# Folding the pooling map into the pooled columns of the input projection on chip

## The diff under test

The 128x128 map of a group is multiplied into the weight columns that make xp. As pooling acts along positions and the map along channels, the two can change places. The host passes these columns transposed (wxp); a new step fold makes the product in eight matmuls of 128x128 for each group into two PSUM banks, and ScalarE copies it as bf16 to the slot of Win from which step B and its halo step read. Step mix is gone: the product with scale and gate follows the pooling in step B, from an fp32 tile in SBUF. In block 0 the first two transposes of block 1 move behind A of group 3. The number of bytes loaded is the same; each third weight load is split in two.

```diff
-            st += halo + [("A", k, 0)] + nxt(("sq", 0), ("sq", 1)) * (k > 0) + prv0(("mix", 3))
-            st += ([("B", -1, 0)] if k == 0 else []) + [("B", k, 0)]
-            st += prv(("out", 0)) + [("mix", k, 0)] + nxt(("var", 0)) * (k > 0) + prv(("pvar", 0)) + [("conv", k, 0)]
+            st += halo + [("A", k, 0)] + nxt(("sq", 0), ("sq", 1)) * (k > 0)
+            st += ([("fold", 0, 0), ("B", -1, 0)] if k == 0 else []) + [("B", k, 0)]
+            st += prv(("out", 0)) + nxt(("var", 0)) * (k > 0) + prv(("pvar", 0)) + [("conv", k, 0)]
...
-            st += ([("A", -1, 1)] if k == 0 else []) + [("A", k, 1)]
+            st += ([("fold", 0, 1), ("A", -1, 1)] if k == 0 else []) + [("A", k, 1)]
...
-            st += ([("A", -1, 2)] if k == 0 else []) + [("A", k, 2)]
-            st += [("mix", k, 1)] + nxt(("var", 1)) * (k > 0)
+            st += ([("fold", 0, 2), ("A", -1, 2)] if k == 0 else []) + [("A", k, 2)]
+            st += nxt(("var", 1)) * (k > 0)
...
-            st += nxt(("var", 1), ("tr", 0), ("tr", 1)) * (k == 0)
-            st += ([("A", -1, 3)] if k == 0 else []) + [("A", k, 3)]
-            st += [("mix", k, 2)] + nxt(("tr", 2)) * (k > 0) + nxt(("pre", 2), ("pre", 3)) * (k == 0)
+            st += nxt(("var", 1)) * (k == 0)
+            st += ([("fold", 0, 3), ("A", -1, 3)] if k == 0 else []) + [("A", k, 3)]
+            st += nxt(("tr", 2)) * (k > 0) + nxt(("tr", 0), ("tr", 1), ("pre", 2), ("pre", 3)) * (k == 0)
...
-                        e.wait_ge(s_w0[3 * j + 2], 16)
+                        e.wait_ge(a_fold, 2 * j + 2)
                         chunk(6 * j + 4, bank(s, "xp")[:, 0:HAL], hTh).then_inc(p_ch, 1)
...
-                elif kind == "mix":
-                    e.wait_ge(d_pool, realB["B", k, j])
-                    if k == 0:
-                        e.wait_ge(d_edge, 2 * j + 2)
-                        e.wait_ge(s_plw, 16)
-                    bank_free(s, "m")
-                    e.matmul(out=bank(s, "m"), lhsT=plw[:, j, :], rhs=pooled[realB["B", k, j] % 2][:, :],
-                             start=True, stop=True).then_inc(p_mix, 1)
+                elif kind == "fold":
+
+                    e.wait_ge(s_plw, 16)
+                    e.wait_ge(s_wxp[j], 16)
+                    for dk in range(8):
+                        part = f"f{dk // 4}"
+                        if dk % 4 == 0:
+                            bank_free(s, part)
+                        i = e.matmul(out=bank(s, part)[:, dk % 4 * 128:dk % 4 * 128 + 128],
+                                     lhsT=wxp[:, j, dk * 128:(dk + 1) * 128], rhs=plw[:, j, :], start=True, stop=True)
+                        if dk % 4 == 3:
+                            i.then_inc(p_fold, 1)
...
+                elif kind == "fold":
+                    for half in range(2):
+                        e.wait_ge(p_fold, 2 * j + 1 + half)
+                        e.activation(out=Win[:, 6 * j + 4, 4 * half:4 * half + 4, :].rearrange("p k n -> p (k n)"),
+                                     in_=bank(s, f"f{half}"), func=AF.Copy).then_inc(a_fold, 1)
...
-                        e.wait_ge(d_pool, realB[s] - 1)
+                        e.wait_ge(d_yb, realB[s] - 1)
...
-                    if realB[s] > 2:
-                        e.wait_ge(p_mix, realB[s] - 2)
-                    e.scalar_tensor_tensor(out=pooled[b][:, :], in0=src[:, HAL:HAL + T], scalar=1.0 / w,
+                    pooled = tmpw[n % 2][:, HAL:HAL + T]
+                    e.scalar_tensor_tensor(out=pooled, in0=src[:, HAL:HAL + T], scalar=1.0 / w,
                                            in1=xpbuf[j][:, HAL:HAL + T], op0=ALU.mult,
...
-                        e.tensor_tensor(out=pooled[b][:, 0:HAL], in0=t16, in1=xpbuf[j][:, HAL:2 * HAL],
+                        e.tensor_tensor(out=pooled[:, 0:HAL], in0=t16, in1=xpbuf[j][:, HAL:2 * HAL],
                                         op=ALU.subtract).then_inc(d_edge, 1)
+                        e.wait_ge(d_edge, 2 * j + 2)
 
                     e.tensor_copy(out=xpbuf[j][:, 0:HAL], in_=xpbuf[j][:, T:T + HAL]).then_inc(d_xh, 1)
-                elif kind == "mix":
-                    n = realB["B", k, j]
-                    e.wait_ge(p_mix, n)
-                    e.wait_ge(a_zp, n)
+                    e.wait_ge(a_zp, realB[s])
+                    e.wait_ge(d_pool, realB[s])
                     if k >= 2:
                         e.wait_ge(p_out, nOut["out", k - 2, 3])
-                    e.scalar_tensor_tensor(out=yT[par(k)][:, 4 + j, :], in0=bank(s, "m"), scalar=pscl(j),
-                                           in1=tmpz[n % 2][:, :], op0=ALU.mult, op1=ALU.mult).then_inc(d_yb, 1)
+                    e.scalar_tensor_tensor(out=yT[par(k)][:, 4 + j, :], in0=pooled, scalar=pscl(j), in1=tmpz[b][:, :],
+                                           op0=ALU.mult, op1=ALU.mult).then_inc(d_yb, 1)
                 elif kind == "V":
...
-                    e.dma_start(out=Win[:, 2 * j:2 * j + 2, :, :], in_=win0_d[2 * j:2 * j + 2, :, :, :].rearrange(
-                        "s p k n -> p s k n")).then_inc(s_w0[j], 16)
+                    n = j // 3 * 5 + 2 * (j % 3)
+                    if j % 3 == 2:
+                        e.dma_start(out=wxp[:, j // 3, :], in_=wxp_d[j // 3, :, :]).then_inc(s_wxp[j // 3], 16)
+                        e.dma_start(out=Win[:, 2 * j + 1, :, :], in_=win0_d[n, :, :, :]).then_inc(s_w0[j], 16)
+                    else:
+                        e.dma_start(out=Win[:, 2 * j:2 * j + 2, :, :], in_=win0_d[n:n + 2, :, :, :].rearrange(
+                            "s p k n -> p s k n")).then_inc(s_w0[j], 16)
```

More of the change, by code:

```diff
@@ L50, in prv @@
             return [] if p < 0 else [(kind, p, i) for kind, i in kinds]
-        def prv0(*kinds):
-            return prv(*kinds) if p >= 0 and layer_of(p) == 0 else []
         head = []
@@ L123, in _order @@
             st += head
-            st += [("V", k, 0), ("vn", k, 0)] + prv0(("mix", 3)) + nxt(("sq", 0))
+            st += [("V", k, 0), ("vn", k, 0)] + nxt(("sq", 0))
             st += [("V", k, 1), ("vn", k, 1)] + nxt(("sq", 1))
@@ L168, in build_nc @@
     plw_d = dt("plw", [128, 4, 128], F32, kind="ExternalInput").ap()
-    win0_d = dt("win0", [24, 128, 8, 128], F32, kind="ExternalInput").ap()
+    win0_d = dt("win0", [20, 128, 8, 128], F32, kind="ExternalInput").ap()
+    wxp_d = dt("wxp", [4, 128, D], F32, kind="ExternalInput").ap()
     winv_d = dt("winv", [D, D], F32, kind="ExternalInput").ap()
@@ L205, in build_nc @@
         tmpv, tmph = tmpa, tmps
-        pooled = [sb(f"pooled{i}", [128, T], BF16) for i in range(2)]
         edge = sb("edge", [128, 4 * HAL], F32)
@@ L230, in build_nc @@
         s_wv = sem("wv_in")
+        s_wxp = [sem(f"wxp{j}_in") for j in range(4)]
         s_wz = [sem(f"wz{h}_in") for h in range(8)]
@@ L234, in build_nc @@
             sem(n) for n in ("ones_done", "zeroed", "rcnt_done", "ident_done", "masked", "rowsums", "cterm_done")]
[L236 to L240, removed]
+        p_tr, p_ch, p_fold, p_v, p_sv, p_out = [
+            sem(n) for n in ("pe_tr", "pe_chunk", "pe_fold", "pe_v", "pe_sv", "pe_out")]
+        a_sq, a_xs, a_fold, a_xa, a_za, a_xp, a_zp, a_vn, a_zh, a_po = [
+            sem(n) for n in ("act_sq", "act_xs", "act_fold", "act_xa", "act_za", "act_xp", "act_zp", "act_vn", "act_zh", "act_po")]
         d_var, d_xs, d_hT, d_halo, d_h, d_g, d_c1, d_c2, d_xh, d_sum, d_pool, d_edge, d_yb, d_bn, d_agg, d_lnv, \
@@ L259, in build_nc @@
         maskv = cst2[:, 128:256]
+        wxp = Wv[:, 4:8, :]
         wm = Wv[:, 0:2, :].rearrange("p k n -> p (k n)").bitcast(F32)
@@ L277, in build_nc @@
         nXs = nSq
-        parts = {"A": ("xa", "gc", "za", "gb"), "B": ("xp", "zp"), "mix": ("m",), "V": ("v0", "v1"), "H": ("z", "u"),
+        parts = {"A": ("xa", "gc", "za", "gb"), "B": ("xp", "zp"), "fold": ("f0", "f1"), "V": ("v0", "v1"), "H": ("z", "u"),
                  "S": ("s",), "tr": ("t",), "setup1": ("r0", "r1")}
@@ L373, in released @@
                     e.wait_ge(a_zp, realB[q])
-                elif part == "m":
-                    e.wait_ge(d_yb, realB["B", q[1], q[2]])
+                elif part == "f0":
+                    e.wait_ge(a_fold, 2 * q[2] + 1)
+                elif part == "f1":
+                    e.wait_ge(a_fold, 2 * q[2] + 2)
                 elif part == "v0":
@@ L780, in _ @@
                     e.wait_ge(s_rows, 2)
+                    e.wait_ge(p_fold, 8)
                     for q in range(4):
@@ L844 @@
     plw = np.ascontiguousarray(a["even_pool_w"][0].transpose(1, 0, 2))
-    win0 = _chunks(a["even_w_in"][0], [c for j in range(4) for c in (j, 8 + j, 12 + j, 4 + j, 16 + j, 20 + j)])
+    win0 = _chunks(a["even_w_in"][0], [c for j in range(4) for c in (j, 8 + j, 12 + j, 4 + j, 20 + j)])
+    wxp = np.ascontiguousarray(a["even_w_in"][0][:, 2 * D:2 * D + 512].T.reshape(4, 128, D))
     winz = _chunks(a["odd_w_in"][0], [c for h in range(8) for c in (16 + h, h)])
@@ L861 @@
```

(2 more changed lines are left out.)

## What the kernel has to compute

```
def multiscale_pool(xp, pool_w, pool_scale):       # windows 2, 4, 8, 16, one per group of 128
    ...
    for g, w in enumerate(POOL_WINDOWS):
        outs.append((trailing_sum_g) / count - xf[..., sl])
    pooled = jnp.stack(outs, axis=2)
    mixed = jnp.einsum('bsgc,gcd->bsgd', pooled, pool_w)
    return mixed.reshape(Bsz, S, B_WIDTH) * pool_scale

def even_layer(h, w_in, conv_w, pool_w, pool_scale, w_out):
    proj = h @ w_in                                # 1024 -> 3072
    xa, gb, gc, za, xp, zp = jnp.split(proj, ...)
    ya = short_gated_conv(xa, gb, gc, conv_w) * silu(za)
    yb = multiscale_pool(xp, pool_w, pool_scale) * silu(zp)
    return concatenate([ya, yb]) @ w_out
```

## Baseline

| | before |
|---|---|
| median of 3 runs | 1022.92 us (1021.62 to 1045.37) |
| the profiled execution | 1022.24 us, span 1020.7 us |
| TensorE busy | 947.7 us, 93% |
| VectorE busy | 585.3 us, 57% |
| GpSimd busy | 405.3 us, 40% |
| ScalarE busy | 338.2 us, 33% |
| mean granted TensorE clock of that core | 0.991 |

### Its profile

One profiled execution on the slowest core, in us unless ns is written; L12 is line 12 of the kernel. 1 busy time (PEld: TensorE's weight loads), 2 busy tenths in 40 slices (PEclk: granted clock), 3 DMA queues, 4 the chain that ended last, 5 costly groups with the idle time before them and its releaser, 6 DMA issues.

```text
span 1020.7 us, 16112 instructions; the slowest of 8 cores (1017.9 to 1020.7 us)
## 1 busy us (share of the span) xinstructions
PE 947.7 (93%) x4907; PEld 452.5 (44%) x5004; DVE 585.3 (57%) x939; ACT 338.2 (33%) x588; POOL 405.3 (40%) x360
## 2 busy tenths in 40 slices
PE   0799999999999999999988999999999999999985
PEld 0344444444444444444434444444444444444442
DVE  2365686777767676676745455454545545454432
ACT  3143333233232423423224242523424252342211
POOL 2141434244243333425444344254434425443444
PEclk9999999999999999999999999999999999999998
DMA  8996332474323342332968324142322414230322
GB/s 174 232 161 151 122 97 72 145 139 141 113 82 105 104 144 64 124 124 73 221 146 205 100 76 148 67 146 74 137 100 77 146 68 144 75 127 28 124 71 96
DMA packets 37332, 120.98 MB, mean 119 GB/s; under 512 B 3824, under 2 KB 4080, under 8 KB 37120
## 3 DMA queue, kind: packets, MB, share of 16 engines
q1 hardware_dynamic: 28400, 103.03, 30.1%
q0 software_dynamic: 8848, 16.91, 11.1%
HBM read 103.28 MB, written 33.55 MB: 134 GB/s over the span
## 4 chain that ended last, share of the span: by engine, by line
PE 71%; DVE 14%; issue 8%; ACT 3%; POOL 2%; DMA 1%; DVEq 1%; POOLq 0%; SPq 0%; ACTq 0%
PE psG L395 37%; PE psO L487 20%; PE psG L447 10%; DVE tmpw L632 5%; DVE xs L578 3%; PE psG L409 2%; ACT tmpo L556 2%; DVE tmpo L716 2%; DMA ring<-x 1%; DVE tmpc L612 1%; DVE hT L586 1%; PE psG L460 1%; DVE pooled L639 1%; PE psG L437 1%; POOL small L766 1%
## 5 line engine op out<-in xcount | busy, mean ns | idle before, releaser
L395 PE MATMUL psG<-hT,Win 128*128 128x512 bf16 x2502 | 570.6, 381 | 10.3 <-DVE hT L586 6.9
L395 PEld LDWEIGHTS psG<-hT,Win 128*128 128x128 bf16 x2560 | 247.6, 98 | 293.5 <-issue 13.7
L772 POOL TENSOR_TENSOR ring<-ring,tmpo 128x1024 f32<-128x1024 f32 x64 | 157.9, 2467 | 61.7 <-DVE tmpo L716 60.2
L556 ACT ACTIVATE tmpo<-psO 128x1024 f32<-128x1024 f32 x61 | 62.4, 1023 | 207.0 <-PE psO L487 204.1
L487 PE MATMUL psO<-Wout,yT 128*128 128x512 bf16 x499 | 114.2, 379 | 0.6
L447 PE MATMUL psG<-Wv,hT 128*128 128x512 bf16 x510 | 114.7, 383 | 0.1
L766 POOL TENSOR_TENSOR small<-small,cstA 128x1 f32<-128x1 f32 x64 | 40.0, 624 | 174.8 <-DVE small L709 174.8
L709 DVE TENSOR_SCALAR small<-small 128x1 f32<-128x1 f32 x64 | 9.8, 154 | 171.2 <-ACT tmpo L556 170.7
L487 PE MATMUL psO<-Win,yT 128*128 128x512 bf16 x442 | 104.3, 383 | 3.6 <-POOL yT L761 2.5
L761 POOL TENSOR_TENSOR yT<-tmpa,tmps 128x512 bf16<-128x512 f32 x64 | 82.6, 1290 | 55.7 <-DVE tmps L678 40.2
L716 DVE SCALAR_TENSOR_TENSOR tmpo<-psO,small,gpo_sb 128x1024 f32<-128x1024 f32 x61 | 78.2, 1281 | 30.0 <-POOL small L766 30.0
(11 more groups left out here) (64 smaller groups left out, 710.3 us busy)
## 6 DMA issues: line engine op xcount, KB each, us to landing
ring<-x SPq DMA_DIRECT2D x128, 512.0 KB, 4.9
x<-ring SPq DMA_DIRECT2D x32, 512.0 KB, 3.0
out<-ring SPq DMA_DIRECT2D x32, 512.0 KB, 2.9
Win<-win POOLq DMA_DIRECT2D x12, 512.0 KB, 10.1
Win<-winz POOLq DMA_DIRECT2D x8, 512.0 KB, 14.7
Wout<-wout POOLq DMA_DIRECT2D x4, 512.0 KB, 20.8
Wv<-winv POOLq DMA_DIRECT2D x4, 512.0 KB, 16.6
Win<-wout POOLq DMA_DIRECT2D x4, 512.0 KB, 14.5
```

The source lines that it names most:

```text
L395: i = e.matmul(out=dst, lhsT=Win[:, slot, dk, :], rhs=rhs[:, dk, :], start=(dk == 0), stop=(dk == 7))
L556: e.activation(out=tmpo[nOut[s] % 2][:, :], in_=pso(k, j), func=AF.Square, accum_out=c_pss(k, j)).then_inc(a_po, 1)
L772: e.tensor_tensor(out=x_in[:, :], in0=x_in[:, :], in1=tmpo[n % 2][:, :], op=ALU.add).then_inc(g_add, 1)
```

## On the chip

The kernel now needs 1.2% less time.

| | before | after |
|---|---|---|
| executions compared | 1021.62 to 1022.92 us | 1009.22 and 1010.06 us |
| ratio to before, 95% interval | | 0.9875 [0.9846, 0.9903] |
| the profiled execution | 1022.24 us | 1009.22 us |
| spans of the cores in it | 1017.9 to 1020.7 us | 1000.6 to 1007.7 us |

The change makes the kernel 1.25 per cent faster: 1022.87 x 0.9875 is 1010.1 us.

A forecast was written before the change was run, and what follows sets the result against it. TensorE was taken to bound the kernel where the change acts. Saving 21.5 us (14.5 of waits, 7.0 of map matmuls) less 9.5 us coming back gives 12 us, so 1022.9 becomes 1011 us, range 1004 to 1018.

The forecast's parts named there:

- TensorE bounds the even blocks and the waits are worth more than the matmuls: Windows from 180 to 420 us: TensorE 97 per cent busy; overall, removed waits save 14.5 us, the 32 map matmuls 7.0.
- the boundary's wait of 4.4 us would leave 1.5 us at the output projection: Where the layers meet: 1.5 us comes back, as the odd layer's first output projection still needs the last pooled product.
- 2 us of the steady waits would return as waits for hT: Steady waits of TensorE: another 2 us turn up again as waits for hT, whose slack is under 1 us.
- the folds would cost 3.5 us, 1.8 for their matmuls and 1.7 for the stall of group 0: Setup: 32 fold matmuls take 1.8 us; group 0, right before its consumer, stalls about 1.7 us for fold and copies.
- the fold of group 2 would stall by 1.5 us: Before work starting at 57.6 us: weights issued from 50.56 us on land 9.8 us later, a stall of some 1.5 us.
- moving two transposes costs 1 us: Two transposes moved behind the fourth group, before scaled rows that TensorE waits for already, cost about 1 us.

## Review

### Why the prediction was right in its sum and wrong in several of its terms

The forecast was 1011 us against 1010.1 measured: 12 us saved, 12.8 found. The main cause is that TensorE, which sets the end, no longer waits for VectorE's pooled tile in the even layer, and no longer makes the map matmuls: from the first output projection to the odd layer's first one core went from 409.6 to 391.9 us, and where the layers meet it won 5.2 us more. Block 0 gives 9.9 us back, mostly because the fold of group 2 waits for late weights. The mechanism was the one forecast; that the sum came out to 1 us is luck in part, as the table at the end of this section shows.

**That TensorE bounds the even blocks and the waits are worth more than the matmuls: right.** With the 32 map matmuls kept and only their input replaced by one that is ready, the kernel took 1007.15 to 1009.23 us against 1023.04. On one core the stretch from the first output projection to the odd layer shrank by 11.6 us from the waits alone and by 6.1 us more where the matmuls were gone too. The prediction had counted 8.6 us of waits there, all that the profile showed; part of the difference is the 0.16 us by which each wait is shown too short, since it is counted from the modelled end of the matmul before it.

**That the boundary's wait of 4.4 us would leave 1.5 us at the output projection: right in the wait, and too small in what it frees.** It left 1.76 us. But the old wait had also lowered the clock: sixteen matmuls behind it took 5.79 us instead of 3.62, and 3.61 us in the changed kernel, a gain of 2.2 us more that the sum did not hold. Both gains need VectorE to make the gated product straight after pooling. Where only the map matmul's input was replaced and the product stayed behind the statistics of the V group, the whole wait moved on to the output projection, 4.37 us, the slow matmuls moved with it (5.89 us for sixteen), and once these are counted only 0.1 of the 5.2 us was won. A wait that is taken away at one consumer is still owed to the next one, unless the producer is moved too.

**That 2 us of the steady waits would return as waits for hT: wrong.** Waits for hT, the transposed normed input, were 5.2 us before and 4.7 after over the span of core 7, none of them between the first output projection and the odd layer, and TensorE was busy for 118.92 and 120.00 of two windows of 120 us. The slack of under 1 us held; that it did because VectorE's reads of the transposes move forward together with TensorE is argued from the order of the steps, and no run tested it.

**That the folds would cost 3.5 us, 1.8 for their matmuls and 1.7 for the stall of group 0: right.** From the first matmul of group 0's fold to the next step 1.72 us passed, 1.11 of them waiting for ScalarE's copy; this holds its own 0.45 us of matmuls, which the prediction counted twice. Once the weights came in time, all four folds together cost 3.4 us up to the first transposes of block 1: 78.09 against 74.64 us on one core, with them and with them left out.

**That the fold of group 2 would stall by 1.5 us: the step that failed by most.** It began 4.4 us late on the slowest core, and by core the wait was 1.6, 3.8, 4.8, 2.7, 1.7, 3.8, 2.5 and 4.4 us. The prediction took the loads as issued from 50.56 us on, as in the kernel before, and 9.8 us to landing. The transposed columns of group 2 (256 KB) were issued at 53.56 us, 3.0 us later, and landed 9.4 us after that, near 63.0, when TensorE had been free since 58.8. So the time to landing was right and the time of issue was wrong. GpSimd's timeline in the changed kernel:

```profile
51.57 1.27 POOL L765 TENSOR_TENSOR yT<-tmpc,tmps 128x512 bf16<-128x512 f32 x1 [11.51 <-DVE tmpc L627]
52.78 0.78 POOL L740 DMA_DIRECT2D Win<-win  x1
53.56 0.57 POOL L737 DMA_DIRECT2D Wv<-wxp  x1
```

GpSimd issues these weights only behind its own convolution step of group 0, at 51.57 us here. Without the folds that step stood at 49.23 us, as before the change (49.22), and the columns have another load ahead of them in the row, 0.78 us. The 2.3 us stand at every step between: VectorE's trailing sum of group 0 starts at 46.46 us instead of 44.12, the convolution's sum on VectorE at 50.61 instead of 48.27. 1.7 us of them are the stall at the first fold, 0.4 a slower stretch of matmuls ahead of it. So this stall passed through VectorE and GpSimd, in order, into the issue time of the weights for a later fold. The Trainium skill, page DMA: Bandwidth & Descriptors, section on the anatomy of one DMA from GpSimd, fits 2.0 us plus the bytes over 436e3 per us, which for 256 KB gives an estimate of 2.6 us. The 9.4 us of this trace decide: the load stood behind 512 KB of other weights, issued 0.78 us before it, while the DMA engines were busy without a break (share 1.04 from 53.5 to 63 us).

The wait had a second price that the sum did not hold. The granted clock of that core was 0.50 of full speed from 62 to 68 us, the lower of its two levels (1.2 of 2.4 GHz), and 32 matmuls took 9.04 instead of 7.07 us. The Trainium skill, page TensorE: Matmul & The Clock Gate, section on how the gate oscillates in real kernels, says that a wait for a DMA can throttle the engine so that the next work starts at the low rate; the trace agrees on seven of eight cores (7.6 to 9.2 us for the 32 matmuls) and not on core 0, which kept its clock after 1.58 us of waiting. With these columns issued near 28 us instead, the wait and the low clock were both gone and the kernel took 1004.0 us, 6 us less. So this term was 4.4 + 2.0 us and not 1.5; the fold's own matmuls at the low clock add 0.4. As the metric is the slowest core, a late arrival counts fully: the core that waited 1.6 us was done in 1000.6 us, the one that waited 4.4 us in 1007.7. (The one that waited 4.8 us was done in 1006.7: it reached the fold 1.7 us earlier and took 8.07 us for the 32 matmuls.)

**That moving two transposes costs 1 us: wrong, it costs nothing.** TensorE waits 2.8 us for scaled rows where it waited 1.9 and 0.8 us before, and with the transposes put back the kernel took 1010.64 to 1010.96 us, not to be told from the changed kernel. Behind these transposes, though, the changed kernel's core 7 took 15.01 us for 64 matmuls, 1.0 us more than the 13.97 at full clock; what lowered the clock there is not shown.

**What the sum left out: 1.1 us behind the boundary.** With the V groups no longer held up, the next output projection waits 1.2 us for its PSUM tile to be read, and the first matmul of the odd layer's map over positions waits 3.6 us for the normed values, where it waited 2.4: 2.6 us are lost. 1.5 us come back later, and this is luck: at the last output projection TensorE waits 2.48 us in both kernels, and behind it sixteen matmuls took 5.30 us before and 3.61 after on this core.

By stretches, on core 7, with what the prediction's terms come to in each (block 0: 6.0 us of costs against one wait of 1.5 and four map matmuls saved; the even blocks: 8.6 us of waits and 27 matmuls less the 2 us for hT; where the layers meet: 4.6 less 1.5), rounded to 0.1 us:

| saved, us | predicted | measured |
|---|---|---|
| block 0 | -3.6 | -9.9 |
| even blocks behind it | 12.5 | 17.7 |
| where the layers meet | 3.1 | 5.2 |
| the rest | 0 | -1.1 |
| sum, taken before rounding | 12.0 | 12.0 |

The errors cancelled. The loss in block 0 was put 6.3 us too low, above all for the late columns. Against that stand the waits of the even blocks, which were worth 3 us more than the profile showed, the 2 us of waits for hT that did not come, and the clock that the boundary's wait had cost. The prediction gave the clock no term, and in this kernel it moved single stretches by up to 2.2 us either way. A sum that is right to 1 us was made of terms wrong by up to 5.

### What to carry to other kernels

When work leaves the loop and goes into the setup, ask of each piece when its data land and which in-order queue issues their load; here 256 KB issued some 25 us earlier raised the gain from 12.8 to 19 us. When a wait is removed, follow the producer to its next consumer: where the layers meet, the gain stayed only because the producer's place in the order changed too. On eight cores, price a wait at the latest core, and look at the matmuls behind it: behind the waits of 4.4 us here the lower clock cost half as much again.

### What the runs showed of the hardware

The clock does not follow the length of the wait alone. At the same fold core 0 waited 1.58 us and kept its clock; its timeline:

```profile
59.02 0.61 PE L442 MATMUL psG<-plw_bf,Wv 128*128 128x128 bf16 x8 [1.58 <-DMA Wv<-wxp]
...
60.15 6.85 PE L398 MATMUL psG<-hT,Win 128*128 128x512 bf16 x31
```

Core 4 waited hardly longer, 1.69 us, and was granted 0.50 from 62 to 64 us. Core 5 waited 3.81 us, made the fold at full speed in 0.61 us and then took 8.75 us for the next 32 matmuls. Short waits of one kind thus cost between 0 and 2.1 us more from core to core. Nor is a wait of one length always followed by the same: behind the 2.48 us wait at the last output projection, sixteen matmuls took over 5 us on all eight cores of the kernel before, and 3.61 us on seven of the eight after the change. What decides is not shown by these runs.

The same load of 256 KB, issued by one program on eight cores, held TensorE up for anything between 1.6 and 4.8 us in one execution. Which traffic of the other cores made the difference was not tried.
